# The 24 choices of the dense tiles spread over the second group's side work

## The chip, the cores and the metric

The kernel runs on one core of a Trainium2 chip. A core has five engines that work side by side, each through its own instructions in program order: TensorE (PE in the profile; PEld is its weight load), VectorE (DVE), ScalarE (ACT), GpSimd (POOL) and SyncE (SP). They hand over to one another with semaphores. Sixteen DMA engines move data between HBM and the on-chip memory. The metric is the device time of one launch in microseconds (us), lower is better.

## The reference

One layer of a streaming encoder in float32, for 1152 tokens of 1024 channels: 1024 tokens of a prompt and 8 streams of 16 tokens. The tokens are nine tiles of 128 rows; tile 8 holds the streams.

```python
z = h @ w_in + b_in                      # h: normalised, modulated input
ha, hb, state = token_mix(...)           # A: attention with forgetting; B: mLSTM matrix memory
hb = (rms_norm(hb) * g_hb) * sigmoid(bo)
merged = sigmoid(ga) * (ha @ w_pa) + sigmoid(gb) * (hb @ w_pb)
x = x + gt1 * (merged @ w_o)
h2 = rms_norm(x) * g_norm2 * (1.0 + sc2) + sh2
# channel mixing: per token and head (8 heads), of 128 x 128 experts the best 16
s = einsum('thpd,hpkd->thpk', (h2 @ w_pq), sub_keys)
sv, si = top_k(s, 16)                    # for both halves of the key
fv, fi = top_k(sv[0][:, None] + sv[1][None, :], 16)
g = softmax(fv)
y = sum_k g_k * gelu(expert_u[e_k] . h2) * expert_v[e_k]
out = x + gt2 * y
```

## The kernel before

**Two ways to the experts.** For six tiles (`ORDER`: 0, 1, 2, 6, 7, 8) the experts of each token are gathered row by row: GpSimd issues indirect DMAs of 128 rows of 1024 values into a ring of 12 slots (`ROWS`). A *unit* is one tile and one head, 48 units in all. Three tiles (`DENSE`: 3, 4, 5) get all 16384 experts by matrix products on TensorE instead (`Dense`), weighted by gates that are zero except for the chosen 16. For these gates each dense tile and head needs a choice too, a *pick*: 24 picks, `dense_pick` on DVE (the same `select` as the choice for a unit), an exponential on ACT, and a score load on SyncE (`load_dense_scores`), which is issued one pick ahead.

**The backbone** is `phase_experts`. DVE runs for each unit: `dots` (16 dot products of gathered rows with h2), `choose` (the choice for two units ahead), `accumulate` (16 weighted sums). Dots and choice form the even half of the unit (half 2n of unit n), the accumulation its odd half (2n + 1).

**Side work.** At the start only tiles 0 to 2 have gone through token mixing. The other two groups (`CHUNKS`: tiles 3, 4, 5, and then 6, 7 with the streams' tile 8) go through it beside the backbone. It is cut into *beats*: per group "attend" (24 or 16), "memory" (12 or 8), "last", "bo" (4), "merge" (8), "out" (8), "norm", "score" (8), "turn". Behind both groups come "turned" (the picks' results turned by TensorE), 48 "gates" beats and 128 "expert" beats. "score" and "turn" have no work for DVE: TensorE multiplies and turns, ACT copies out and stores. The first gates beat needs TensorE's last transposes and ACT's copies (`scalar_turned`).

**The planner** is `side_beats`. It writes a list of beats, each with a cost (TensorE's and ACT's time), a time on DVE (`vector`) and a number of DVE steps. It walks through the list and gives each beat a half: a half is full when the costs since the last border exceed `HALF` (25.5 us) plus the DVE times of the beats placed so far. A pick has cost 0, DVE time 9.5 and 4 steps. In the second group a pick stands behind each attend beat and then behind each memory beat, until the 24 are placed.

**Order on the engines.** All of SyncE, ACT and DVE run through the same halves in the same order; TensorE runs its work in a fixed order without the planner and is held by semaphores. `paced` spreads a half's DVE steps evenly over its 16 dots or accumulations; during the choice of a unit no side step runs. ACT takes a beat's exponentials, copies and sigmoids in order, and at the end of an even half the gelu and softmax of a unit.

**Waits inside the beats.** In "attend", the scores of a beat are issued by TensorE after the output of the beat two before it; DVE takes their row maximum (L1707) and a reciprocal (L1714). In "bo" DVE multiplies by ACT's sigmoid (L2103); TensorE begins "merge" when all four have been used. In "merge" DVE multiplies (L2111) and adds; TensorE may run ahead by four blocks. In "out" DVE adds the input row block, which SyncE loads (L1957). "norm" has five DVE pieces: L2138, L2141, L2144 and twice eight of L2156.

Of the kernel before, what the change touches and what calls it, by code (L numbers as in the profile page):

```python
# [2313 lines left out]
def side_beats():  # L2314

    beats = []
    for c, tiles in enumerate(CHUNKS):
        NL = len(tiles)  # L2320
        picks = [("pick", u, 0, 9.5, 4) for u in range(Dense.PICKS)] if c else []
        for b in range(8 * NL):
            t = tiles[b % NL]
            beats.append((("attend", c), b, 1.75 * (t + 1) + 0.5, 0.4 + 0.14 * (t + 1), 2))
            beats += picks[b:b + 1]
        for b in range(BH * NL):
            beats.append((("memory", c), b, 10, 1.5, 4))
            beats += picks[8 * NL + b:8 * NL + b + 1]
        beats.append((("last", c), 0, 14, 1.5, 4))
        beats += [(("bo", c), b, 5.7, 0.6, 1) for b in range(4)] + [(("merge", c), b, 16.4, 1.8, 3) for b in range(KD)]  # L2330
        beats += [(("out", c), b, 5.7, 0.8, 1) for b in range(KD)] + [(("norm", c), 0, 28, 6, 4)]
        beats += [(("score", c), b, 7.4, 0, 0) for b in range(PH)] + [(("turn", c), 0, 9, 0, 0)]
    early = len(beats)
    beats += [("turned", 0, 3, 0, 0)] + [("gates", b, 5.2, 2.8, 2) for b in range(Dense.GROUPS // 2)]
    beats += [("expert", e, 11.2, 0.6, 1) for e in range(PK)]
    halves = [[] for _ in range(2 * UNITS + 1)]
    n, spent, end = 0, 0.0, HALF
    for i, (kind, b, cost, vector, steps) in enumerate(beats):
        while n < 2 * UNITS and spent + cost / 2 > end:
            n, end = n + 1, end + HALF  # L2340
        at = min(n, 2 * (CHUNK2 - 2)) if i < early else n
        halves[at].append((kind, b, steps))
        spent, end = spent + cost, end + vector
    return halves
# [6 lines left out]
def phase_experts(nc, io, keep, later_parts, hT, branchT, modT, A2, ident, ones, score_rows, x1_rows, h2_rows, g2_rows, gate_rows):  # L2351
# [8 lines left out]
    with ExitStack() as ctx:  # L2360
# [64 lines left out]
        rest.append(Rest(io, signals[1], 2, *towards, earlier=rest[0]))  # L2425
        dense = Dense(nc, io, m, side, ps, keep, tok, hT, branchT, ident, gate_rows)
        halves = side_beats()
        block = ctx.enter_context(nc.Block())

# [557 lines left out]
```

## Time and profile before

| | |
|---|---|
| time of three runs, median (lowest to highest) | 4836.98 us (4826.63 to 4850.88) |
| the profiled execution's own time | 4837.17 us |
| its span, first to last instruction | 4835.3 us |
| mean granted TensorE clock | 0.81 |
| busy: PE, DVE, POOL, ACT | 77%, 64%, 37%, 18% |

Before about 1510 us the first tiles go through token mixing alone. Then the stretches are: the first group's side work to 2194 us, the second group's to 2917 us, the gates to 3246 us, and the expert beats to 4750 us. A window row gives the length, then for each engine its busy time and number of instructions, then the granted clock, the DMA share and GB/s. A wait row reads: who waited on which line, for whom, how long in total, how many times, and the longest. In a timeline row the first two numbers are the start and the duration; the bracket holds the idle time before it and who ended that.

### The profile page before, as it was taken

Reading aid. Unit: us, or ns where it says so; the run is one execution under the profiler, and the core shown is the slowest. Engines: PE = TensorE matmul, PEld = TensorE weight load, DVE = VectorE, ACT = ScalarE, POOL = GpSimd, SP = SyncE. Lnnn points to the kernel's source line nnn. Section 1 sums busy time; section 2 is a strip of 40 time slices with the busy share of each in tenths; the row PEclk is TensorE's granted clock in tenths of the full one; section 3 lists DMA queues with packets and bytes.
Section 4 is the critical chain, followed back from the end, with each engine's and each line's share of the span. In section 5 each row is a group of like instructions: output and inputs, shape, how many; then the busy total and the mean of one; then the engine's idle time right before and its main releaser. Section 6 shows DMA issues by size and latency. Waiting matters only on the chain.

```text
span 4835.3 us, 36660 instructions
## 1 busy us (share of the span) xinstructions
PE 3744.2 (77%) x11136; PEld 2123.5 (44%) x11136; DVE 3088.9 (64%) x5993; ACT 860.8 (18%) x1669; POOL 1799.2 (37%) x1567
## 2 busy tenths in 40 slices
PE   7897879967964866877846965569989989998992
PEld 2443555444542443444533534544444444444441
DVE  1122121022117888887986887768988888888887
ACT  1022100011011322112311126741100000000100
POOL 0000000000005566553103663336666666666564
PEclk9996669958985556986658976569999999999996
DMA  6101220012337888996325987679999999999997
GB/s 249 37 29 50 83 92 26 18 71 76 102 141 276 288 299 331 356 336 240 97 63 217 377 326 258 209 253 402 409 407 404 407 403 404 401 408 409 395 396 278
DMA packets 404679, 1211.75 MB, mean 251 GB/s; under 512 B 38924, under 2 KB 133260, under 8 KB 400020
## 3 DMA queue, kind: packets, MB, share of 16 engines
q0 software_dynamic: 221184, 805.40, 43.8%
q10 hardware_dynamic: 107024, 210.04, 11.7%
q1 hardware_dynamic: 76304, 194.34, 11.1%
q8 instruction: 74, 1.21, 0.1%
q14 instruction: 93, 0.76, 0.0%
HBM read 1143.24 MB, written 66.39 MB: 250 GB/s over the span
## 4 chain that ended last, share of the span: by engine, by line
DVE 20%; DMA 15%; PE 15%; issue 9%; POOL 8%; ACT 1%; SPq 0%; ACTq 0%; DVEq 0%; POOLq 0%
DMA expert_rows<-in_expert_u,expert_index 11%; POOL expert_rows L2555 8%; PE ps_all L1978 6%; DVE acc L2764 3%; DVE expert_rows L2748 2%; PE ps_all L2279 2%; DVE keep L2255 1%; PE ps_all L2001 1%; DMA expert_rows<-in_expert_v,expert_index 1%; PE ps_all L1646 1%; DVE half_index L2643 1%; PE ps_all L1616 1%; PE ps_all L1619 1%; DVE half_index L2640 1%; DVE hot L2660 1%
## 5 line engine op out<-in xcount | busy, mean ns | idle before, releaser
L2555 POOL DMA_INDIRECT expert_rows<-in_expert_v,expert_index x768 | 894.7, 1165 | 969.9 <-DVE acc L2764 425.9
L2555 POOL DMA_INDIRECT expert_rows<-in_expert_u,expert_index x768 | 894.2, 1164 | 593.5 <-DVE acc L2764 204.4
L2748 DVE CUSTOM_DVE_ANT_0 expert_rows<-expert_rows,h_rows_sb 128x1024 f32<-128x1024 f32 x768 | 921.9, 1223 | 170.0 <-DMA expert_rows<-in_expert_u,expert_index 161.3
L2764 DVE SCALAR_TENSOR_TENSOR acc<-expert_rows,weights,acc 128x1024 f32<-128x1024 f32 x756 | 935.7, 1290 | 22.9 <-DMA expert_rows<-in_expert_v,expert_index 20.9
L2299 PE MATMUL ps_all<-branchT,side 128*128 128x512 f32 x1536 | 722.0, 622 | 104.1 <-DVE side L2264 97.9
L2290 PE MATMUL ps_all<-hT,branchT 128*128 128x384 f32 x2048 | 696.0, 494 | 48.6 <-ACT side L2238 35.0
L2290 PEld LDWEIGHTS ps_all<-hT,branchT 128*128 128x128 f32 x2048 | 394.1, 193 | 359.3 <-issue 126.9
L2299 PEld LDWEIGHTS ps_all<-branchT,side 128*128 128x128 f32 x1536 | 302.4, 199 | 481.9 <-issue 333.2
L1978 PE MATMUL ps_all<-hT,side 128*128 128x384 f32 x1152 | 400.2, 506 | 69.6 <-ACT hT L2059 20.9
L1978 PEld LDWEIGHTS ps_all<-hT,side 128*128 128x128 f32 x1152 | 226.2, 198 | 232.1 <-ACT hT L2059 21.5
L2279 PE MATMUL ps_all<-keep 128*128 128x128 f32 x768 | 171.5, 410 | 134.1 <-DVE keep L2255 76.3
L2279 PEld LDWEIGHTS ps_all<-keep 128*128 128x128 f32 x768 | 157.5, 311 | 148.2 <-DVE keep L2255 89.8
L1017 POOL COPY sel_head<-keep 4x128 f32 x4 | 1.1, 282 | 538.3 <-POOLq L68 435.9
L2238 ACT ACTIVATE side<-ps_all 128x384 f32<-128x384 f32 x128 | 59.9, 489 | 758.7 <-PE ps_all L2290 758.5
L590 POOL COPY sel_pair<-keep 8x256 f32 x4 | 1.6, 395 | 498.9 <-POOLq L68 397.9
L2255 DVE TENSOR_TENSOR keep<-keep,iota 128x1024 f32<-128x1024 f32 x96 | 117.2, 1222 | 69.5 <-PE ps_all L2279 68.9
L1638 PE MATMUL ps_all<-consts,side 128*128 128x128 f32 x240 | 59.8, 421 | 116.4 <-ACT side L1738 116.4
L374 PE MATMUL ps_blkA<-hT,w_ringA 128*128 128x384 f32 x384 | 126.9, 495 | 19.7 <-DMA w_ringA<-in_w_blk 19.7
L383 PE MATMUL ps_rowB<-w_rowsB,hT 128*128 128x512 f32 x288 | 127.0, 604 | 7.9 <-DMA w_rowsB<-in_w_row 7.9
L374 PE MATMUL ps_blkB<-hT,w_ringB 128*128 128x384 f32 x384 | 125.9, 492 | 6.4 <-DMA w_ringB<-in_w_blk 6.4
L2621 ACT ACTIVATE gelu<-dots 128x16 f32<-128x16 f32 x48 | 10.4, 216 | 611.5 <-DVE dots L2748 611.4
L2202 ACT ACTIVATE keep<-keep 128x128 f32<-128x128 f32 x384 | 116.2, 388 | 10.4 <-DVE keep L2255 7.7
(380 smaller groups left out, 4513.1 us busy)
## 6 DMA issues: line engine op xcount, KB each, us to landing
branchT<-in_expert_uT ACTq DMA_DIRECT2D x128, 512.0 KB, 7.4
branchT<-in_expert_vj ACTq DMA_DIRECT2D x128, 512.0 KB, 9.6
w_mod_ring<-in_w_mod SPq DMA_DIRECT2D x12, 2048.0 KB, 10.3
gate_rows<-branchT ACTq DMA_DIRECT2D x12, 2048.0 KB, 11.2
keep<-gate_rows ACTq DMA_DIRECT2D x32, 768.0 KB, 12.3
side<-in_w_blk SPq DMA_DIRECT2D x40, 512.0 KB, 7.0
expert_rows<-in_expert_u,expert_index POOLq DMA_INDIRECT x768, 12.7
expert_rows<-in_expert_v,expert_index POOLq DMA_INDIRECT x768, 11.6
```

The source lines that it names most:

```text
L374: mm = pe.matmul(ps[:, j, c, 0:TC], w[:, j, k, :], hT[:, k, c * TC:(c + 1) * TC], start=(k == 0), stop=(k == KD - 1))
L383: mm = pe.matmul(ps_row[:, (r * NT + t) % 2, :], hT[:, k, t * P:(t + 1) * P], wr[:, k, :], start=(k == 0), stop=(k == KD - 1))
L1978: mm = pe.matmul(ps[:, n % 4, 0:TC], self.w[:, n % WEIGHTS, k, :], src(k), start=(k == 0), stop=(k == KD - 1))
L2202: act.activation(own, own, ACT.Copy, scale=self.dT[:, d, 2, t + n:t + n + 1]).then_inc(self.one_scaled, 1)
L2238: act.activation(self.W[:, e % 4, :], self.ps[:, e % 2, 0:TC], ACT.Gelu).then_inc(self.act_ready, 1)
L2255: dve.tensor_tensor(self.one[:, b % 3], self.dT[:, d, 0:2, t:t + 4].unsqueeze(3).to_broadcast([P, 2, 4, PK]), self.iota[:, :, :].unsqueeze ...
L2279: mm = pe.matmul(ps[:, b % 4, n * PK:(n + 1) * PK], self.one[:, b % 3, 0, n, :], self.one[:, b % 3, 1, n, :], start=True, stop=True)
L2290: mm = pe.matmul(ps[:, e % 2, 0:TC], self.uT[:, e % 4, k, :], self.h2T[:, k, :], start=(k == 0), stop=(k == KD - 1))
L2299: mm = pe.matmul(ps[:, 2 + 2 * d + c, :], self.W[:, e % 4, d * P:(d + 1) * P], self.vj[:, e % 4, c * 512:(c + 1) * 512], start=(e == 0), s ...
L2555: pool.indirect_dma_start(rows[:, r % ROWS, :], None, io[table], bass.IndirectOffsetOnAxis(ap=eidx[:, q % 3, k:k + 1], axis=0)).then_inc(r ...
L2748: dve.tensor_tensor_reduce(rows[:, r % ROWS, :], rows[:, r % ROWS, :], h2[:, :], 1.0, 0.0, ALU.mult, ALU.add, dot[:, j, k:k + 1]).then_inc ...
L2764: dve.scalar_tensor_tensor(own, rows[:, r % ROWS, :], wgt[:, j, k:k + 1], own, ALU.mult, ALU.add).then_inc(row_used, 1)
```

## The change

In `side_beats` the picks no longer stand behind one attention or memory beat each. When the second group's list is complete, it is walked once; the picks are put in where the costs spent so far pass each 25th part of the whole. So the 24 are even in cost from the second group's attention to its scores. Nothing else is touched: the same beats, the same functions, the same number of picks, in the same order among themselves.

```diff
-        picks = [("pick", u, 0, 9.5, 4) for u in range(Dense.PICKS)] if c else []
+        start = len(beats)
         for b in range(8 * NL):
             t = tiles[b % NL]
             beats.append((("attend", c), b, 1.75 * (t + 1) + 0.5, 0.4 + 0.14 * (t + 1), 2))
-            beats += picks[b:b + 1]
         for b in range(BH * NL):
             beats.append((("memory", c), b, 10, 1.5, 4))
-            beats += picks[8 * NL + b:8 * NL + b + 1]
...
         beats += [(("score", c), b, 7.4, 0, 0) for b in range(PH)] + [(("turn", c), 0, 9, 0, 0)]
+        if c:
+            whole, spent, mixed = sum(cost for _, _, cost, _, _ in beats[start:]), 0.0, []
+            for one in beats[start:]:
+                mixed.append(one)
+                spent += one[2]
+                picked = sum(kind == "pick" for kind, *_ in mixed)
+                mixed += [("pick", u, 0, 9.5, 4) for u in range(picked, min(Dense.PICKS, int(spent / whole * (Dense.PICKS + 1))))]
+            beats[start:] = mixed
```

## Rows read from the trace of the kernel before

**Rows 1.** The page's first line: the span.
```profile
span 4835.3 us, 36660 instructions
```
**Rows 2.** Windows: length, busy PE, PEld, DVE, ACT, POOL, clock, DMA, GB/s.
```profile
2142.70:2172.30 29.60, 29.43 (x105) 17.67 (x106) 27.83 (x70) 4.32 (x11) 22.91 (x18) 0.89 0.96 359
2172.30:2194.30 22.00, 22.00 (x92) 13.42 (x91) 19.87 (x16) 7.54 (x15) 16.18 (x15) 1.00 1.04 410
2251.50:2365.70 114.20, 87.44 (x276) 53.38 (x274) 108.24 (x347) 33.63 (x70) 16.51 (x16) 0.62 0.36 106
2365.70:2600.10 234.40, 125.08 (x397) 80.77 (x397) 182.17 (x668) 58.02 (x133) 16.05 (x16) 0.60 0.24 73
2600.10:2749.70 149.60, 135.62 (x404) 79.31 (x405) 125.75 (x213) 19.39 (x29) 95.08 (x80) 0.93 0.94 362
```
**Rows 3.** Waits of DVE from 2365.7 to 2600.1 us (total, times, longest).
```profile
DVE branchT L2103 <- ACT side L2039: 18.7, 3, 10.8
DVE keep L1820 <- PE ps_all L1695: 8.4, 8, 1.4
DVE side L1860 <- ACT l_inv L1792: 7.8, 4, 2.4
DVE l_nmax L1707 <- PE ps_all L1623: 2.9, 3, 1.3
```
**Rows 4.** Waits of DVE from 2600.1 to 2916.6 us.
```profile
DVE side L2111 <- PE ps_all L2001: 14.9, 5, 5.4
DVE side L2138 <- PE ps_all L2010: 6.9, 1, 6.9
...
DVE branchT L2124 <- PE ps_all L1978: 6.1, 1, 6.1
DVE branchT L2124 <- DMA side<-in_xT: 6.0, 5, 2.4
```
**Rows 5.** Timeline: end of the second group's norm, start of the gates.
```profile
2824.57 1.69 DVE L2156 TENSOR_TENSOR hT<-hT,modT 128x128 f32<-128x128 f32 x8
...
2917.96 1.25 ACT L2193 ACTIVATE keep<-ps_all 128x384 f32<-128x384 f32 x3 [6.93 <-DMA x_rows<-side]
...
2918.55 1.22 DVE L2255 TENSOR_TENSOR keep<-keep,iota 128x1024 f32<-128x1024 f32 x1 [0.62 <-ACT keep L2193]
```
**Rows 6.** Timeline: first group's norm ends, second group's first row maximum.
```profile
2137.92 4.90 ACT L2059 ACTIVATE hT<-hT,modT,A 128x384 f32<-128x384 f32 x8 [14.68 <-DVE hT L2144]
...
2230.43 1.09 DVE L1707 TENSOR_REDUCE l_nmax<-ps_all 128x1 f32<-128x896 f32 x1 [22.76 <-PE ps_all L1623]
```
**Rows 7.** Timeline: one pick, and the attention chain from reciprocal to scores.
```profile
2300.60 0.16 DVE L1714 RECIPROCAL l_rinv<-l_rsum 128x1 f32<-128x1 f32 x1
...
2303.02 0.15 DVE L2679 RECIPROCAL dense_gates_inv<-dense_gates_sum 128x1 f32<-128x1 f32 x1
...
2311.03 0.79 PE L1623 MATMUL ps_all<-keep,consts 128*128 128x128 f32 x2
...
2313.45 0.18 DVE L2690 COPY dense_tok<-picked_f 128x32 f32<-128x32 f32 x1
```
**Rows 8.** Waits of DVE in the first group, 1510 to 2194.3 us.
```profile
DVE l_nmax L1707 <- PE ps_all L1623: 29.1, 14, 3.9
DVE side L2111 <- PE ps_all L2001: 19.0, 7, 3.8
...
DVE branchT L2103 <- ACT side L2039: 6.4, 1, 6.4
```
**Rows 9.** The chain that ended last, first blocks of merge (start, us).
```profile
2605.52 7.53 PE ps_all L1978 x16
2613.05 2.58 PE ps_all L2001 x8
2615.63 5.16 PE ps_all L1978 x16
```
**Rows 10.** ACT's groups from 2600 to 2916 us: count, busy, mean ns, idle.
```profile
L2571 ACT ACT_TABLE_LOAD x4 | 5.1, 1283 | 0.1
```

## The prediction

> **What bounds the kernel now.** The page comes first: its span is 4835.3 us [rows 1], the execution 4837.17 us, 0.2 us from the median of 4836.98. VectorE (DVE) carries the gathered experts: 48 units, each with an even half (16 dot products beside side beats, then the choice for a later unit) and an odd half (16 accumulations beside side beats). DVE takes everything in program order, so a length of time is DVE's own work plus its waits for others. I read the windows by stage, then the waits of DVE.
>
> Where no side beat needs DVE, an even half lasts 29.6 us and an odd one 22.0 [rows 2]. The two halves that hold 22 and more of the picks last 114.2 and 234.4 us, and the transfers fall to a DMA share of 0.36 and 0.24 there [rows 2]. That looks like the loss, but the gathers stop because DVE is full: 108.24 of 114.2 us busy in the first, 182.17 of 234.4 in the second. A DMA that is idle then costs nothing unless DVE waits. So the change can only win what DVE waits. Between 2365.7 and 2600.1 us this is 18.7 us on the first "bo" beats, 8.4 and 7.8 in the memory beats, 2.9 in the attention beats [rows 3]; behind it, 14.9 in the merge beats, 6.1 and 6.0 in the out beats, 6.9 in the norm beat [rows 4]. Together 71.7 us. I leave out the waits under 3 us and those for gathered rows, which I take to stay.
>
> The second thing to see is a chain that has no DVE work in it. When the norm beat ends (2824.57 + 1.69 = 2826.3 us), TensorE (PE) turns rows, computes scores, turns again and turns the dense picks; ScalarE (ACT) copies them out at 2917.96 and DVE's first gates beat starts at 2918.55, having waited 0.62 us [rows 5]. So the chain takes 92.3 us, and DVE arrives together with it. In the first group the same kind of chain (norm ended at 2137.92 + 4.90 = 2142.8) released DVE only at 2230.43, after 22.76 us of waiting [rows 6].
>
> **The change, part by part.** It removes no instruction and adds none, except activation table loads (below). I added up the planner's costs in both orders. The last half before the gates is half 34 either way. Before, picks 0 to 8 lie in half 23 and 9 to 23 in half 24. After, halves 23 to 34 hold 1, 2, 3, 1, 3, 2, 2, 2, 2, 3, 2 and 1. The attention beats now reach to half 27, memory lies in 27 and 28, bo begins in 29, merge lies in 29 to 31, out in 32, and **norm opens half 33** (before: it closed half 31).
>
> Own work up to the norm's end. A pick costs DVE 2313.45 + 0.18 - 2303.02 = 10.6 us less the accumulation of 1.3 inside it, so 9.3 [rows 7]. Three picks now come after the norm: -27.9. The norm comes one even half later: +29.6. It is spread over the first 7 of the 16 accumulations of half 33: +7 x 22.0/16 = 9.6. The sums that close the tile in half 31 came behind the norm and are now ahead of it: three operations over 1024 columns; the nearest row is DVE's operation of that width, 1.22 us [rows 5], so 3.7. Sum: -27.9 + 29.6 + 9.6 + 3.7 = **+15.0 us**.
>
> Waits up to the norm's end, by kind.
> - Attention. From the reciprocal of a beat to the end of the scores two beats on is 2311.82 - 2300.76 = 11.1 us of PE and ACT [rows 7]. A pick between two beats covers that, which is why the wait is 2.9 now. After, five pairs of beats (2-3, 4-5, 9-10, 11-12, 13-14) have none between them; their own spacing is 3 to 6 us, so at worst 5 x 6.2 = 31. The first group, all without picks, waits 29.1 us in 24 beats [rows 8], 1.2 each, so 16 x 1.2 = 19.4. I take 19.4 as the nearer row: +16.5.
> - Memory: 16.2 now, because steps of picks and memory come back to back; with accumulations between them I take 10: -6. Bounds 5 and 16.
> - bo: the beats now begin after a choice of 10 us instead of behind the last memory step, so 1 instead of 18.7: -17.7. Bound: 6.4, the first group's [rows 8].
> - Merge: PE needs 7.53 + 2.58 = 10.1 us for the first pair of blocks after a stop and 5.16 + 2.58 = 7.7 for the next [rows 9]. In half 29 bo and merge lie in one half with steps 1.2 us apart, so 9 + 6, and 6 more in half 30: 21, where the first group has 19.0 [rows 8] and now stands 14.9: +6.
> - Out: 12.1 now; picks ahead of each four beats let PE run ahead: 9, -3. Norm: 5 for 6.9: -2.
>
> Sum: +16.5 - 6 - 17.7 + 6 - 3 - 2 = **-6.2 us**. The norm ends 15.0 - 6.2 = 8.8 us later.
>
> From there the chain decides. DVE still has 9 accumulations (12.4), picks 21 and 22 (18.6), half 34 with pick 23 (38.9) and one accumulation (1.4) before its first gates beat: 71.3 us against a chain of 92.3. So a **new wait of some 21 us** appears in the first gates beat, where now there is 0.6, and whatever DVE gains behind the norm goes into it. Everything after starts 8.8 us late and is unchanged: 4837.2 + 8.8 = 4846.
>
> Small parts. Each pick moves one score load on SyncE's queue, one pick ahead of need; the weight loads queued behind it are themselves prefetched, so nothing, or 2 to 3 us (an out beat's longest wait for a load is 2.4 now [rows 4]) where a load for an out beat stands behind it. The picks' exponentials now alternate with the sigmoids of bo and merge, so ACT must load a table some 12 times there at 1.283 us each [rows 10]: 15 us on an engine that is busy 19 of 150 us in that stretch [rows 2]; of it at most 1 us per pick shows, if the first merge beat behind a pick waits for its sigmoid: 0 to 6, and I take 0 because the pick's last step and an accumulation cover it. The Trainium skill (ScalarE: Activation LUTs, "What ACT_TABLE_LOAD costs") puts a switch at about 2.66 us with the drain; by that the load on ACT would be 32 us and the sum the same. GpSimd's gathers only follow DVE, 0.
>
> **Rivals.**
> 1. The picks fill more than I allow. If DVE's waits ahead of the norm fall from 71.7 to 38, because a pick covers PE's work in merge, out and memory wholly and the attention waits stay near 6, the norm ends 15.0 - 33.7 = 18.7 us earlier: **4818**. For it: half 23 has no wait at all. Against it: the first group pays 29.1 and 19.0 in these beats.
> 2. **Slower: PE's clock in the merge beats.** Now picks are away from them, PE is busy 135.6 of 149.6 us and the granted clock is 0.93, mostly the upper level (2.4 GHz); in the attention beats, broken up by picks, it is 0.62 and 0.60, mostly the lower (1.2 GHz) [rows 2]. With six picks among eight merge beats, PE stops and starts again. If the four pairs of blocks that follow picks 12 to 15, in halves 29 and 30 where DVE waits for PE anyway, run at the lower level, each costs 7.7 us more: +31, so **4877**. It decides from the point where PE's work no longer fits beside DVE's: at the upper level 4 x 5.2 + 16 x 7.7 = 144 us of bo and merge [rows 9] stand against 2 x 22.0 + 29.6 + 6 x 9.3 = 129 us of rows and picks in halves 29 to 31 [rows 2, 7], and some 20 of the beats' own, so little drop is needed. Against it: PE is asked for that work nearly without pause. A rule of the Trainium skill bears on this (TensorE: Matmul & The Clock Gate, "The HAM clock gate"): the array's clock is throttled by default and activity releases it. The two stretches agree with it, and by it this rival would come about if the picks open gaps in PE's work.
> 3. The change doesn't do what it says where it matters: the chain after the norm is shorter because the stores in it no longer compete with gathers (DVE stands still). If 92.3 falls by 15, the time is 4846 - 15 = **4831**, and the wait 6 us.
>
> **How the numbers follow.** Forecast 0.50, rival 1 0.17, rival 2 0.17, rival 3 0.16. 0.5% is 24 us, about what a measurement of this kernel can tell from no change. The bounds of the waits (attention 31 for 19.4, bo 6.4 for 1, memory 16 for 10, loads and tables up to 9) give up to 4878; the low side reaches to rival 1 and a little below it for the scatter of the three runs. Range 4814 to 4880. Faster by over 0.5%: half of rival 1 and little else, 0.11. Slower: rival 2 and the upper part of the forecast, 0.27. Within: 0.62.
>
> **What would show it.** In the changed kernel: DVE's wait for ACT or PE ahead of the first gates beat at 15 to 25 us (rivals 1 and 2 keep it, rival 3 makes it 6); bo's wait near 1; attention near 19 (rival 1: under 8); merge near 21 at a clock over 0.9 (rival 2: over 40, clock under 0.8); the norm ending near 2835 us (rival 1: 2808). A halves count that ends elsewhere than half 34, or a gates stretch of other length than before, would make the prediction wrong.

## The result and the profile after

The changed kernel takes 4857.18 us (median of 13 runs, 4842.73 to 4864.20) against 4836.98 us: the ratio is **1.0039, interval 1.0029 to 1.0049**, a loss of 0.39%. That is slower by less than the 0.5% that was set as the bound, as forecast, though twice the forecast 9 us and on its slow side. The profiled execution took 4842.73 us (span 4840.9), one of the fastest of the thirteen.

Two single executions can't be subtracted whole: the second group's first odd half, half 23, begins at 2241.7 us in this trace and at 2251.5 in the one of before, though the code ahead of it is the same. So everything below is counted from the start of half 23 in each trace. The first gates beat then stands at 684.7 us instead of 667.0, and the first half behind the gates begins at 1010.0 instead of 994.6: **15.4 us later**, which is most of the measured 20.

The windows of after, with the same columns as in [rows 2]: attention, memory, bo and merge, out, and from the norm to the gates.
```profile
2241.70:2446.00 204.30, 127.51 (x465) 79.13 (x463) 170.84 (x440) 56.39 (x105) 79.37 (x64) 0.68 0.58 184
2446.00:2588.60 142.60, 50.98 (x161) 36.00 (x162) 105.63 (x320) 30.80 (x74) 34.44 (x32) 0.52 0.48 148
2588.60:2750.20 161.60, 144.76 (x439) 84.52 (x438) 135.80 (x341) 33.01 (x50) 50.87 (x48) 0.95 0.76 252
2750.20:2821.00 70.80, 41.21 (x126) 24.08 (x125) 61.07 (x198) 5.22 (x14) 16.06 (x16) 0.81 0.69 232
2821.00:2915.50 94.50, 71.19 (x278) 45.42 (x277) 81.63 (x210) 25.64 (x51) 45.94 (x32) 0.83 0.77 271
```
The transfers are spread now (DMA share 0.58 and 0.48, where it was 0.36 and 0.24), and nothing came of it, because DVE had hardly waited for gathered rows there: 1.2 us in all ahead of the norm of before. In the attention window DVE is busy 170.84 of 204.3 us, 84%, where the packed half of before had 95% [rows 2].

The waits of DVE, by window, in the form of [rows 3, 4]. A row maximum (L1707) waits for TensorE's scores and a reciprocal (L1714) for ACT's exponential. A memory beat has three steps that wait: L1811 for the head's keys that ACT scales (L1751), L1815 for ACT's second exponential (L1774), L1820 for TensorE. L1860 belongs to the end of a head. First the attention beats (2241.7 to 2446.0):
```profile
DVE l_nmax L1707 <- PE ps_all L1623: 21.6, 5, 5.2
DVE l_rinv L1714 <- ACT side L1733: 5.8, 4, 2.6
```
Then memory (2446.0 to 2588.6):
```profile
DVE side L1815 <- ACT side L1774: 9.9, 3, 4.5
DVE keep L1820 <- PE ps_all L1695: 8.9, 8, 2.5
DVE side L1860 <- ACT l_inv L1792: 6.7, 4, 2.4
DVE side L1811 <- ACT side L1751: 6.4, 1, 6.4
```
Then bo and merge (2588.6 to 2750.2), and out to the last half before the gates (2750.2 to 2915.5):
```profile
DVE side L2111 <- PE ps_all L2001: 19.9, 3, 9.6
DVE branchT L2103 <- ACT side L2039: 0.7, 1, 0.7
```
```profile
DVE branchT L2124 <- DMA side<-in_xT: 6.7, 3, 2.6
DVE side L2138 <- PE ps_all L2010: 5.5, 1, 5.5
```
The wait for bo is gone (0.7 where [rows 3] have 18.7). Attention has 27.4 us where there were 2.9, and memory 32.4 where there were 19.5, both with the waits under 3 us (of after, 0.5 us that the rows leave out).

The timeline from the norm's last piece to the gates answers to [rows 5]; the middle rows are ACT's copies, each behind a store.
```profile
2841.65 1.70 DVE L2156 TENSOR_TENSOR hT<-hT,modT 128x128 f32<-128x128 f32 x8
...
2914.95 1.02 ACT L2069 ACTIVATE side<-ps_all 128x1024 f32<-128x1024 f32 x1 [4.16 <-DMA score_rows<-side]
...
2921.02 1.02 ACT L2069 ACTIVATE side<-ps_all 128x1024 f32<-128x1024 f32 x1 [3.54 <-DMA x_rows<-side]
...
2925.83 1.26 ACT L2193 ACTIVATE keep<-ps_all 128x384 f32<-128x384 f32 x3 [3.79 <-DMA x_rows<-side]
2926.43 1.23 DVE L2255 TENSOR_TENSOR keep<-keep,iota 128x1024 f32<-128x1024 f32 x1 [9.61 <-ACT keep L2193]
```
The norm ends at 2843.35 us, 601.7 after the start of half 23, where it was 574.7: **26.9 us later**. The chain behind it takes 83.1 us instead of 92.3, and the first gates beat has waited 9.6 us. So 26.9 - 9.2 = 17.7 us at the gates; the gates stretch itself gave 2.3 us back.

### The profile page after: what moved, and what is told of

Read it like the earlier page. It is cut to its first block, busy times and chain, and to the rows that moved or that the text cites. A ratio compares the mean times of both kernels' runs of the same rounds, so it can differ in the third digit from the quotient of the medians.

```text
span 4840.9 us, 36689 instructions
## 1 busy us (share of the span) xinstructions
PE 3722.9 (77%) x11136; PEld 2112.6 (44%) x11136; DVE 3085.2 (64%) x5993; ACT 873.7 (18%) x1679; POOL 1797.6 (37%) x1567
## 4 chain that ended last, share of the span: by engine, by line
DVE 22%; DMA 15%; PE 13%; issue 10%; POOL 8%; ACT 1%; SPq 0%; ACTq 0%; DVEq 0%; POOLq 0%
DMA expert_rows<-in_expert_u,expert_index 10%; POOL expert_rows L2561 8%; PE ps_all L1978 5%; DVE expert_rows L2754 3%; DVE acc L2770 3%; PE ps_all L2279 2%; DMA expert_rows<-in_expert_v,expert_index 2%; DVE keep L2255 1%; PE ps_all L1646 1%; PE ps_all L2001 1%; DVE half_index L2649 1%; DVE half_index L2646 1%; DVE hot L2666 1%; DVE hot L2669 1%; DVE picked_f L2670 1%
## 5 line engine op out<-in xcount | busy, mean ns | idle before, releaser
L2279 PE MATMUL ps_all<-keep 128*128 128x128 f32 x768 | 172.0, 411 | 129.6 <-DVE keep L2255 76.4
L1638 PEld LDWEIGHTS ps_all<-consts,side 128*128 128x128 f32 x240 | 44.1, 208 | 169.7 <-ACT side L1738 169.6
## 6 DMA issues: line engine op xcount, KB each, us to landing
gate_rows<-branchT ACTq DMA_DIRECT2D x12, 2048.0 KB, 10.9
keep<-gate_rows ACTq DMA_DIRECT2D x32, 768.0 KB, 12.3
expert_rows<-in_expert_v,expert_index POOLq DMA_INDIRECT x768, 10.4
```

Of the source, the lines that this page charges most:

```text
L1638: mm = pe.transpose(ps[:, 4 + g % 2, (kt % 4) * P:(kt % 4 + 1) * P], self.prob[:, b % 2, kt * P:(kt + 1) * P], ident)
L2279: mm = pe.matmul(ps[:, b % 4, n * PK:(n + 1) * PK], self.one[:, b % 3, 0, n, :], self.one[:, b % 3, 1, n, :], start=True, stop=True)
```

## The experiments

Two theories stood after the result. **N**: the time follows the end of the norm, and the norm is late because attention and memory beats without a pick between them wait for TensorE and ACT. **M**: the cost lies in bo and merge, where picks now stand among sigmoids and ACT alternates its tables. In the kernels e1 to e4, e6 and e9 only the places of the 24 picks in the second group's list differ; the list has the attend beats at 0 to 15, memory 16 to 23, last 24, bo 25 to 28, merge 29 to 36, out 37 to 44, norm 45, score from 46. The places are given as the number of the beat that the pick follows. The walk of the change is replaced so:

```diff
-            whole, spent, mixed = sum(cost for _, _, cost, _, _ in beats[start:]), 0.0, []
-            for one in beats[start:]:
+            mixed = []
+            for i, one in enumerate(beats[start:]):
                 mixed.append(one)
...
+                mixed += [("pick", u, 0, 9.5, 4) for u in range(Dense.PICKS) if at[u] == i]
             beats[start:] = mixed
```

The changed kernel's own places are 1, 3, 5, 7, 8, 10, 12, 14, 16, 18, 20, 23, 25, 29, 30, 32, 33, 35, 36, 40, 44, 45, 48, 51. Ratios are against the kernel before, on the same chip: it took 4835.21 us beside e1 to e4 and 4839.57 us beside e5 to e9, so kernels of different sets are compared by their ratios and not by their times. The last columns come from each kernel's timeline: from the start of half 23 to the end of the norm, from there to the first gates beat, and from the start of half 23 to the first half behind the gates.

| kernel | time, us | ratio, interval | norm ends | chain behind it | behind the gates |
|---|---|---|---|---|---|
| before | 4836.98 | 1 | 574.7 | 92.3 | 994.6 |
| changed | 4857.18 | 1.0039 (1.0029 to 1.0049) | 601.7 | 83.1 | 1010.0 |
| e1 first 12 beside attend | 4822.08 | 0.9970 (0.9956 to 0.9985) | 572.4 | 82.3 | 979.5 |
| e2 last 12 packed | 4857.19 | 1.0041 (1.0028 to 1.0053) | 595.7 | 93.8 | 1013.4 |
| e3 all before the norm | 4849.95 | 1.0033 (1.0021 to 1.0045) | 591.1 | 93.1 | 1011.2 |
| e4 memory without picks | 4813.93 | 0.9951 (0.9939 to 0.9964) | 552.8 | 93.3 | 969.2 |
| e5 sigmoid for the picks | 4856.75 | 1.0040 (1.0027 to 1.0053) | 602.7 | 81.6 | 1006.2 |
| e6 bo covered | 4806.77 | 0.9931 (0.9915 to 0.9947) | 544.0 | 94.2 | 964.3 |
| e7 small head loads | 4851.44 | 1.0025 (1.0013 to 1.0037) | 599.6 | 82.2 | 1006.9 |
| e9 norm late | 4820.12 | 0.9952 (0.9935 to 0.9969) | 563.2 | 86.5 | 977.6 |

**e1: the first twelve back beside attend beats.**
```diff
+            at = (0, 1, 2, 3, 4, 5, 6, 7, 8, 9, 10, 11, 25, 29, 30, 32, 33, 35, 36, 40, 44, 45, 48, 51)
```


> Picks 0 to 11 stand one beside each of the second group's first twelve attend beats again; picks 12 to 23 stand where the changed kernel has them. Theory N (the time follows the moment at which the second group's norm ends, and the changed kernel's norm ends late because waits of the attention and memory beats, 27 and 32 us, stand where the kernel before waits 3 and 20): the attention waits fall to about 5 us and the memory waits, without picks, to about 15, the norm ends about 12 us earlier than in the kernel before, counted from half 23, the time is about 4815 to 4825. Theory M (the cost lies in the merge and bo beats, where ACT changes tables for the picks and DVE is late for TensorE): these beats are as in the changed kernel, so the time stays at about 4857.

Measured: 4822.08 us, ratio 0.9970 where the changed kernel has 1.0039, some 33 us less, with the same places for bo, merge, out and norm as that. The waits of DVE from half 23 to the gates:
```profile
DVE side L2111 <- PE ps_all L2001: 21.2, 3, 10.8
DVE side L1815 <- ACT side L1774: 12.6, 2, 9.6
DVE keep L2255 <- ACT keep L2193: 10.3, 1, 10.3
DVE branchT L2124 <- DMA side<-in_xT: 6.8, 3, 3.3
DVE l_nmax L1707 <- PE ps_all L1623: 6.4, 1, 6.4
```
Attention waits 6.4 + 1.1 us (27.4 in the changed kernel), and the norm ends 29.3 us earlier. Merge waits 21.2 where the changed kernel has 19.9 and costs nothing in the comparison. The time is what N said, and this excludes M as the cause. Two numbers missed. Memory waits 24.4 us with L1811, L1820 and L1860, not 15; the first beat behind the attention has 7.9 of it (4.9 and 3.0), and the third has 9.6, where ACT had waited for the landing of head 2's loads. And the norm ends only 2.3 us earlier than in the kernel before, not 12: of the 15.1 us that e1 is ahead of that kernel behind the gates, 10.0 come from the shorter chain behind the norm (82.3 for 92.3).

**e2: the other half of the change.** Picks 0 to 11 as in the changed kernel, 12 to 23 one behind each beat, as densely as the kernel before packs its own, but from the last memory step on.
```diff
+            at = (1, 3, 5, 7, 8, 10, 12, 14, 16, 18, 20, 23, 24, 25, 26, 27, 28, 29, 30, 31, 32, 33, 34, 35)
```


> Picks 0 to 11 stand where the changed kernel has them; 12 to 23 stand one beside each beat from the last memory step on (last, bo, merge 0 to 6), so the norm closes half 31 as in the kernel before. Theory N: attention and memory still wait 27 and 32 us, bo waits little, DVE's own work ahead of the norm is that of the kernel before, so the norm ends 10 to 20 us later than there and the chain behind it takes 92 us again: about 4850 to 4857. Theory M: more picks stand among sigmoids, so it is slower than the changed kernel, over 4862.

Measured: 4857.19 us, the changed kernel's time, with 21.5 + 5.8 us of attention waits. With e1, the whole loss sits in the first twelve picks. The norm ends 21 us later than in the kernel before and 6 us earlier than in the changed one, but the chain takes 93.8 again, so nothing is left of it.

**e3: even, but ahead of the norm.**
```diff
+            at = (1, 3, 5, 7, 9, 10, 12, 14, 16, 18, 19, 21, 23, 25, 27, 28, 30, 32, 34, 36, 37, 39, 41, 43)
```


> All 24 picks even over the beats ahead of the norm, counted in beats; the norm closes half 31 as in the kernel before. Theory N: attention and memory wait as in the changed kernel (27 and 32 us), bo and merge together 25, out and norm 15; that is about 25 us more than the kernel before, nothing of it made up by a shorter chain: 4855 to 4865. If instead it is the place of the norm (two halves later) that costs the time and not the waits, this kernel is as fast as the kernel before, 4837 or less.

```profile
DVE l_nmax L1707 <- PE ps_all L1623: 22.1, 5, 5.3
DVE side L2111 <- PE ps_all L2001: 18.7, 5, 6.8
DVE branchT L2103 <- ACT side L2039: 11.6, 1, 11.6
DVE side L1815 <- ACT side L1774: 10.3, 3, 4.8
```
Measured: 4849.95 us (ratio 1.0033; its interval overlaps the changed kernel's). The norm stands where the kernel before has it, and the loss is there all the same. So the place of the norm is not the cause; the waits are. It came out 5 us under the range that N gave: memory waits 26.0 (with L1820 4.3 and L1860 4.4) rather than 32, out and norm 9.7 rather than 15, bo and merge 30.3 rather than 25.

**e4: picks beside all sixteen attend beats, none in memory, eight over merge and out.**
```diff
+            at = (0, 1, 2, 3, 4, 5, 6, 7, 8, 9, 10, 11, 12, 13, 14, 15, 29, 31, 33, 35, 37, 39, 41, 43)
```


> A pick beside each of the sixteen attend beats, none in the memory beats, eight spread over merge and out, all ahead of the norm. Theory N: attention waits 3 us, memory about 15, bo under 6, merge 15 to 20, out and norm 15, together 55 to 60 where the kernel before waits 76: 4815 to 4822, faster than both kernels. Theory M: eight picks among sigmoids and outs cost what they cost in the changed kernel, 4845 or more.

```profile
DVE branchT L2103 <- ACT side L2039: 13.2, 4, 7.8
DVE side L2111 <- PE ps_all L2001: 11.9, 2, 7.0
DVE side L2138 <- PE ps_all L2010: 9.3, 1, 9.3
DVE keep L1820 <- PE ps_all L1695: 7.7, 8, 2.1
DVE branchT L2124 <- PE ps_all L1978: 7.6, 1, 7.6
```
Measured: 4813.93 us, **0.9951** of the kernel before, 1 us under N's range. Attention has no wait; memory has 13.7 without any pick in it (7.7 and, below the rows, 3.6 and 2.4), less than with picks. So N was too wide there: memory beats need no pick between them. What they need is one ahead of the first, as the first memory beat shows in the changed kernel, without one behind the last attention beat, and then in e4, with one.
```profile
2466.77 0.29 DVE L1811 TENSOR_SCALAR side<-side,keep 128x128 f32<-128x128 f32 x1 [6.39 <-ACT side L1751]
2471.52 0.29 DVE L1815 TENSOR_TENSOR side<-side,ps_all 128x128 f32<-128x128 f32 x1 [4.47 <-ACT side L1774]
```
```profile
2451.27 0.29 DVE L1811 TENSOR_SCALAR side<-side,keep 128x128 f32<-128x128 f32 x1
2451.96 0.29 DVE L1815 TENSOR_TENSOR side<-side,ps_all 128x128 f32<-128x128 f32 x1 [0.40 <-ACT side L1774]
```
The wait for bo is still there, 13.2 where under 6 was expected, for bo follows the memory step closely.

**e6: e4 with its last eight put where DVE still waited.**
```diff
+            at = (0, 1, 2, 3, 4, 5, 6, 7, 8, 9, 10, 11, 12, 13, 14, 15, 24, 28, 30, 32, 34, 36, 39, 42)
```


> e4 with its last eight picks put where DVE still waits: one behind the last memory step, one behind bo, then one per two merge beats and two in the out beats, all ahead of the norm. Theory N: of e4's 13.2 us for bo and 11.9 for merge some 12 go, so 5 to 12 us faster than e4, about 4803 to 4809. If these waits only move (TensorE's own chain through bo and merge is what takes the time), the time is e4's 4814.

```profile
DVE side L2111 <- PE ps_all L2001: 12.3, 3, 4.9
DVE keep L1820 <- PE ps_all L1695: 7.6, 8, 2.1
...
DVE branchT L2103 <- ACT side L2039: 6.4, 2, 3.4
```
Measured: 4806.77 us, ratio **0.9931**, faster than both kernels. By the ratios it is some 10 us under e4, by the traces 5 us (964.3 and 969.2), and the intervals of the two overlap by a little, so the step from e4 to e6 alone is not settled. bo waits 6.4 instead of 13.2; the out beats wait 1.2 in place of 7.6; merge has not moved.

**e9: e4 with the norm behind one more half.**
```diff
+            at = (0, 1, 2, 3, 4, 5, 6, 7, 8, 9, 10, 11, 12, 13, 14, 15, 29, 31, 33, 35, 37, 45, 47, 49)
```


> e4 with three of its picks moved behind the norm, which then opens half 33 as in the changed kernel, and nothing else of it. This measures the place of the norm alone. By the terms of the sum: DVE's own work ahead of the norm is 11 to 15 us more, the chain behind the norm 9 us shorter, the first gates beat waits about 10 us: 2 to 6 us slower than e4, 4816 to 4820. If the late norm were the main cost of the change, it would be 20 us slower, 4834.

```profile
DVE branchT L2103 <- ACT side L2039: 13.6, 4, 8.2
DVE keep L2255 <- ACT keep L2193: 12.3, 1, 12.3
```
Measured: 4820.12 us, ratio 0.9952 where e4 has 0.9951, so the times show no difference (the 6 us between the medians are those of two sets). In the traces the norm ends 10.4 us later, the chain is 6.8 us shorter, the wait at the gates is 12.3 us, and the first gates beat stands 3.6 us later. This is the forecast's second mechanism alone: the trace shows it, and what it costs is too small to be seen in the time. The 20 us of a late norm as main cost are excluded.

**e5: no table changes for the picks among bo and merge.**
```diff
-                    act.activation(dg[:, :], dfv[:, :], ACT.Exp, bias=dneg[:, :], accum_out=dgsum[:, :]).then_inc(dexp_ready, 1)
+                    act.activation(dg[:, :], dfv[:, :], ACT.Exp if n < 12 else ACT.Sigmoid, bias=dneg[:, :], accum_out=dgsum[:, :]).then_inc(dexp_ready, 1)
```


> The changed kernel, but for picks 12 to 23 ACT takes the sigmoid in place of the exponential (the gates of half the dense choices are other numbers), so that the picks among bo and merge need no other activation table. Theory N (the cost lies in the attention and memory beats): the table loads in the bo and merge beats go, 12 of 1.28 us on ACT, and the time stays within 5 us of the changed kernel's 4857. Theory M (the alternation of tables delays the merge beats): 10 us or more faster than it.

ACT's table loads from bo to the gates, in the changed kernel and then in e5 (count, busy us, mean ns, idle before):
```profile
L2039 ACT ACT_TABLE_LOAD x7 | 9.0, 1283 | 2.4 <-PE ps_all L1978 2.3
L2583 ACT ACT_TABLE_LOAD x7 | 9.0, 1283 | 0.6 <-DVE dense_neg_best L2661 0.5
```
```profile
L2583 ACT ACT_TABLE_LOAD x2 | 2.6, 1283 | 0.8 <-DMA h_rows<-side 0.8
...
L2039 ACT ACT_TABLE_LOAD x1 | 1.3, 1283 | 1.6 <-PE ps_all L1978 1.6
```
Measured: 4856.75 us, the changed kernel's time, ratio 1.0040 for 1.0039, with 11 loads fewer. Merge waits 21.3. The table loads cost nothing that the time shows.

**e7: the loads of the second group's heads 2 and 3 cut to 8 of 128 columns.**
```diff
+        n = 8 if h >= 2 and self.NL == 2 else BD
+        own = slice(self.own.start, self.own.start + n) if n < BD else self.own
...
+        sp.dma_start(kb[:, :, 0:n], self.kb_rows[:, self.own_tiles, h * BD:h * BD + n]).then_inc(loaded, 16)
```


> The changed kernel, with the second group's loads of heads 2 and 3 in the memory beats cut to 8 of 128 columns (these heads compute with what the buffers held). Theory L (part of the memory waits is the landing of the head loads, which are issued when a head is finished and now land beside gathers: ACT's scaling waits 11 us for one): DVE's wait for ACT in the memory beats falls from 9.9 us by 3 to 6 and the time by 3 to 8, about 4850 to 4854. If the landing does not depend on the bytes but on the queue behind the gathers, nothing changes.

Measured: 4851.44 us (ratio 1.0025, overlapping the changed kernel's interval). DVE's wait for ACT (L1815 in the changed kernel) fell from 9.9 to 6.7 us, so the bytes of the loads carry about 3 us of it. The 3 us lie in the third and the fifth memory beat (3.01 and 2.44 us in the changed kernel, 1.63 and 0.82 here), where ACT first scales the keys of heads 2 and 3. The waits of the first beat, 6.4 and 4.5, are 5.2 and 4.2 here.

## Why the prediction held, point by point

The verdict, no change beyond 0.5%, held, and in part by luck: with the waits as they were measured and the rest of the sum as forecast, the loss would have been 15.0 + 16.2 = 31.2 us, over the bound. Two other errors took back a good part of it.

**The frame held.** DVE's order was computed rightly: every half of the changed kernel holds the beats that the text named. The claim that idle DMA engines cost nothing while DVE is full was right: the transfers were evened out and the kernel lost time. A wait appeared before the first gates beat where there was 0.6. Of the signs that the prediction named, half 34, bo, merge and merge's clock came as said; attention (27.4 for near 19), the norm's end, the wait at the gates (9.6 for 15 to 25) and the gates stretch (2.3 us shorter, not equal) did not.

**DVE's own work ahead of the norm** was put at +15.0 us. The norm ended 26.9 us later, and all waits ahead of it sum to 92.6 us where they were 76.4 (small ones included), so own work is +10.7. About 2.3 of the 4.3 us between lie in the seven accumulations of half 33 ahead of the norm's end: taken at 9.6 us, they took 7.3, the first two of them 1.42 together. Where the rest lies is open.

**Attention** was taken at 19.4 of a range up to 31; it was 27.4 (21.6 for the scores, 5.8 for ACT's exponential). The rate of the first group was the wrong row to lean on. A likely reason, that no run isolates: its beats run over 512 to 768 columns and not 896 and 1024, and ACT's operation on them (L1738) takes 0.83 us at the median there and 1.1 us here. A slower TensorE does not explain the waits either: the granted clock is 0.68 in this window and 0.62 in the packed half of before [rows 2]. The mechanism shows in the row maxima of half 24: the first follows a pick and waits for nothing, the next has no pick ahead of it.
```profile
2294.54 0.17 DVE L2696 COPY dense_tok<-picked_f 128x32 f32<-128x32 f32 x1
2295.96 1.22 DVE L1707 TENSOR_REDUCE l_nmax<-ps_all 128x1 f32<-128x1024 f32 x1
2304.61 1.09 DVE L1707 TENSOR_REDUCE l_nmax<-ps_all 128x1 f32<-128x896 f32 x1 [2.73 <-PE ps_all L1623]
```

**Memory was the step that failed.** It was put at 10 us against 16.2, a gain of 6, because accumulations stand between its steps; it was 32.4 against 19.5, a loss of 12.9. Two things had no term. The first is the border between attention and memory: the first memory beat needs the keys that ACT scales (L1751) only behind the last attention output, and the pick that used to stand between is gone. L1811 waits 6.4 us for them; L1815 waits 4.5, while ACT waits 3.7 for head 1's loads, which SyncE issues only behind the last attention output too (e7 left them whole). These are 10.9 us where the kernel before has 2.8 in all; e4 and e6, with a pick at that place, have 0.4 and 0.6, and e1, e2 and e3, without, 7.9 to 10.9. The second is the landing of the loads for heads 2 and 3, which are issued when a head is finished: 3.0 and 2.4 us in the third and fifth beat, where before has none, and e7 takes 3 us of them away. Together these are 8.1 + 5.4 = 13.5 us, and with 0.6 less in the other steps the 12.9. TensorE's clock has no part in it: it is 0.52 in this window and 0.51 from 2447 to 2572 us in the kernel before.

**bo, merge, out, norm** were put at 1, 21, 9 and 5 and were 0.7, 19.9, 6.7 and 5.5.

**The chain behind the norm** was taken as unchanged at 92.3 and was 83.1. DVE arrived 73.5 us behind the norm's end (forecast 71.3), 4.6 of them waits for ACT's exponential of the late picks (L2685), which had no term. So the wait was 9.6, not 21. This is the third rival in part: the last copies waited 4.16, 3.54 and 3.79 us for stores. In the kernel before the same three are
```profile
2900.91 1.02 ACT L2069 ACTIVATE side<-ps_all 128x1024 f32<-128x1024 f32 x1 [9.43 <-DMA score_rows<-side]
...
2910.00 1.02 ACT L2069 ACTIVATE side<-ps_all 128x1024 f32<-128x1024 f32 x1 [6.57 <-DMA x_rows<-side]
```
and the 6.93 us of [rows 5], 11.4 us more together. The last 18 us of the chain, before and after, show the DMA share beside it, 1.03 and 0.65:
```profile
2900.00:2918.00 18.00, 4.15 (x17) 3.35 (x17) 16.76 (x49) 3.11 (x4) 6.76 (x7) 0.50 1.03 418
```
```profile
2908.00:2926.00 18.00, 7.93 (x45) 6.87 (x45) 8.33 (x27) 4.60 (x7) 0.94 (x1) 0.66 0.65 233
```
In every kernel with picks behind the norm (changed, e1, e5, e7, e9) the chain is 82 to 87 us, in every one without (before, e2, e3, e4, e6) 92 to 94. That thinner gathers are the reason is argued from these rows, not tested alone.

**The sum** by its own terms, with what was measured in brackets: own +15.0 (+10.7), waits -6.2 (+16.2), chain 0 (-9.2), so +8.8 (+17.7). Three misses: the waits, most of all memory (+12.9 where -6 stood) and then attention (+24.5 for +16.5), and against them DVE's own work and the chain.

**Rival 2**, the clock of TensorE in the merge beats, did not come: the granted clock was 0.95 there at 144.76 us busy of 161.6. The rule that the prediction takes from the Trainium skill (TensorE: Matmul & The Clock Gate, "The HAM clock gate"), that activity releases the clock, agrees with this stretch: the picks opened few gaps. That TensorE ran ahead while DVE chose is the likely reason, and no run tests it. **Rival 1** was right that the picks can fill the waits, but only where they stand beside the attention beats, as e4 and e6 do.

## What to carry to other kernels

Filler work belongs where the engine that carries it would otherwise wait, and its worth is read from that engine's waits by stage, not from idle transfers or from an even spread. Independent work put between two dependent beats of a chain hides the chain once per gap: here a pick of 9.3 us covers 11 us of TensorE and ACT, so a pair of attention beats without one costs up to 5 us, while all eight out beats of the kernel before, without any, wait 12.1 us together. The same holds once for the border between two kinds of beats, where the first beat of the next kind begins a chain of its own. And when two chains meet, move neither by itself: what e2 gained ahead of the norm was taken back by the chain behind it, and what e1 gained over the kernel before lay mostly in that chain.

## What the runs showed of the hardware

ACT's table loads take 1.283 us each. Taking 11 of 14 out of a stretch where ACT had slack changed nothing in the time (e5, ratio 1.0040 for 1.0039). The Trainium skill (ScalarE: Activation LUTs, "What ACT_TABLE_LOAD costs") gives 2.66 us for a switch, with a drain. This trace does not agree: in the changed kernel the load that starts at 2928.63 us follows an operation that ends at 2928.62, and the next operation starts at 2929.93, so a switch took 1.31 us there.

ACT waited 3.5 to 4.2 us for stores of 384 and 512 KB at a DMA share of 0.65, and 6.6 to 9.4 us for the same stores at a share of 1.03.

With the loads of two heads cut from 128 KB to 4 and 8 KB each (e7), the median time from issue to landing between 2380 and 2600 us is 2.1 to 2.7 us, where the changed kernel's whole loads have 3.3 to 3.5. So most of a landing of this size did not depend on its bytes.
